# The last pair of token tiles takes its experts from one dense pass over the table instead of 256 gathers

## The chip, the core and the metric

One core of a Trainium2 chip. The metric is device time in microseconds of one launch, the median of the runs shown. TensorE (PE) multiplies, VectorE (DVE) and ScalarE (ACT) do the elementwise work, GpSimd (POOL) issues the gathers, SyncE (SP) issues plain loads and stores; all transfers run on the core's 16 DMA engines.

## What is computed

A decoder trunk of two layers on x of 512 tokens by 1024 channels, float32. Each layer adds a token mixer (attention, gated spatial mixing and a short convolution that share one input and one output projection) and then a retrieval of experts:

```python
q = (ht @ w_query).reshape(T, 8, 256)
s1 = einsum(q[..., :128], sub_keys[0]); s2 = einsum(q[..., 128:], sub_keys[1])
v1, i1 = top_k(s1, 16); v2, i2 = top_k(s2, 16)
sc, ci = top_k(v1[:, None] + v2[None, :], 16)
e_idx = i1[ci // 16] * 128 + i2[ci % 16]
gate = softmax(sc)
a = einsum(expert_u[e_idx], h2)        # one dot of 1024 per token and expert
x = x + einsum(gelu(a) * gate, expert_v[e_idx])
```

Each token has 8 heads with 16 experts each, 128 in all, out of 16,384 per layer. An expert's u and v lie side by side as one row of 8 KB of `uv`. A final RMSNorm ends the trunk.

## The kernel before

**Tiles, passes, slots.** The 512 tokens are four tiles of 128. The dense work goes in five passes: layer 0 with tile 0, tile 1 and tiles 2 and 3 together, layer 1 with tiles 0 and 1, then 2 and 3. The experts of one tile and layer are 128 slots, so there are 8 x 128 = 1024 slots in one sequence (`NSLOTS`). Slot n is expert number n mod 128 of each of the 128 tokens of its tile:

- POOL gathers 128 rows of 8 KB into one of nine places of `arena` by indirect DMA (line 848), once the slot nine before has been summed.
- VectorE forms the dots of the u halves with h (line 1558).
- ScalarE makes gelu, weight, and a diagonal matrix of the weights (lines 1090, 1094, 1102).
- TensorE multiplies the v halves by the diagonal and accumulates in two PSUM banks over the tile (line 1896). It does so in four quarter tiles of 64 by 64. A few slots (`on_vector`, line 346) are added to x by VectorE instead (`add_weighted`, line 1518).
- After a tile's last slot `add_experts` (line 1505) adds the banks to x.

**Order of the work.** Every engine runs its own program over the slots. Between slots it advances a generator of dense steps (`dense`, one per engine, 262 steps in the last pass) to the number that `due(n)` gives (line 342); ScalarE and VectorE use `due(n - 3)`, POOL `due(n - 8)`. `pace(p)` (line 324) says over which slots pass p is spread:

```python
return first_slot(p - 1), first_slot(p) - 20
```

So the dense work of the last pair (tiles 2 and 3 of layer 1) lies in slots 512 to 748. Its matmuls (lines 1574, 1656, 1783, 1822) are float32; transposes by TensorE are at lines 1726, 1749 and 1802. The weights come as units of 1 MB into three places `unit`, loaded by SP, each when the unit before it in its place has been used.

**Routing.** The top-k and the softmax of two heads at a time are a chunk: 26 parts on VectorE (`routing`, line 1146; one-hot products at lines 1249 to 1254). There are four chunks per tile and 32 in all. `route_at(r)` (line 359) gives the slot at which chunk r begins and how many parts it does per slot: mostly one part a slot, a chunk every 27 slots.

**The end.** `final(t)` on ScalarE, POOL and VectorE (lines 1061, 820, 1527) squares, takes the root and scales tile t; SP stores it. Tiles 0 and 1 go in the slots of the last pair, tiles 2 and 3 after the last slot.

Of the kernel before, what the change touches and what calls it, by code (L numbers as in the profile page):

```python
# [14 lines left out]
P = 128  # L15
# [24 lines left out]
P_STEP, PV_STEP, OUT_STEP, AT_STEP, ATT_TAIL = 2, 4, 5, 6, 7  # L40


def trunk_kernel(nc, x_d, norm1_g, w_in, b_forget, sgu_g, w_spatial, b_spatial, conv_w, mix_g, w_out,
# [103 lines left out]
    def unit_before(n):  # L147

        same = [m for m in range(n) if homes[m] == homes[n]]
        return units[same[-1]] if same else None  # L150

# [160 lines left out]
    NSLOTS = first_slot(NP)  # L312
# [11 lines left out]
    def pace(p):  # L324
        if p <= 2 and len(passes[1][1]) == 1:
# [4 lines left out]
            return (0, split) if p == 1 else (split, end)  # L330
        return first_slot(p - 1), first_slot(p) - 20

    def steps_done(n):
# [6 lines left out]
        return total + max(n + 1 - first_slot(NP - 1), 0)  # L340
# [31 lines left out]
    def routes(n):  # L372

        return [r for r in range(NSLOTS // CS) if 0 <= n - route_at(r)[0] < -(-route_parts(r) // route_at(r)[1])]

# [5 lines left out]
    def gates_no(r):  # L381

        return r + 1

# [4 lines left out]
    with ctx:  # L389
# [16 lines left out]
        mixC = sb("mixC", [P, CC, MT * P])  # L406
        gain = sb("gain", [P, D])
        scores = sb("scores", [P, 2, UNITS, KEYS])
        kT = sb("kT", [P, AC, T])
        v_nat = sb("v_nat", [P, TILES, AW])  # L410
        qT = sb("qT", [P, AC, MT * P])
        ug = sb("ug", [P, MT, 2 * GW])
# [3 lines left out]
        region = sb("region", [P, 2576])  # L416
# [7 lines left out]
        drs = sb("drs", [P, MI, P])  # L424
        keysT = sb("keysT", [P, 2, KEYS])
        wsp = sb("wsp", [P, GG, P])
        sgu_b = sb("sgu_b", [P, GW])
# [16 lines left out]
        def cut(region, at, shape):  # L444
# [4 lines left out]
            if len(shape) == 2:  # L449
                v = v.rearrange("p (a b) -> p a b", a=shape[0])  # L450
            return v, at + n
# [57 lines left out]
        fin, _ = cut(h_rows[:, 3 * D:], 0, [MT, D])  # L509
# [71 lines left out]
        s_st = [sem(f"stored{n}") for n in range(MT)]  # L581
# [77 lines left out]
        def all_steps(dense, last_norms):  # L659
            for p in range(NP):  # L660
                yield from dense(p)
            yield from last_norms(NP - 1)
# [10 lines left out]
        def _(sp):  # L673
# [69 lines left out]
            sp.wait_ge(s_h, 2 * first_seq[NP])  # L743
            sp.dma_start(gain[:], final_g.rearrange("(a d) -> a d", a=1).broadcast_to([P, D])).then_inc(s_gain, 16)
            for t in range(TILES):
                sp.wait_ge(s_out, t + 1)
                sp.dma_start(out_d[t * P:(t + 1) * P, :], fin[:, t % MT, :]).then_inc(s_st[t % MT], 16)
            for t in range(MT):
                sp.wait_ge(s_st[t], 16 * len(range(t, TILES, MT)))

        @block.gpsimd
        def _(pool):
# [72 lines left out]
            def last_norms(p):  # L825

                for t in range(TILES):
                    if t not in passes[p][1]:
                        yield from final(t)

            work, count = all_steps(dense, last_norms), [0]
            advance(work, steps_ahead(), count)
            for n in range(NSLOTS):
                advance(work, due(n - POOL_LAG) - count[0], count)
                seq, j = n // SLOTS, n % SLOTS
# [16 lines left out]
            for t in passes[NP - 1][1]:  # L852
                advance(final(t), 10 ** 6, count)

        @block.scalar
        def _(act):
# [203 lines left out]

            def final(t):
                act.wait_ge(s_xe, (L - 1) * TILES + t + 1)
# [3 lines left out]
            def last_norms(p):  # L1066
                for t in range(TILES):
                    if t not in passes[p][1]:
                        yield from final(t)

            act.wait_ge(s_setup, 10)
            nc.scalar.activation(junk16[:, 0:2], ones[:], ACT.Square)
            work, count = all_steps(dense, last_norms), [0]
# [870 lines left out]
```

## Time and profile before

| | |
|---|---|
| Runs | 2942.65, 2943.79, 2944.88 us; median 2943.79 |
| Profiled execution, span from first to last instruction | 2935.5 us, 8.3 under the median |
| Mean granted TensorE clock | 0.824 of 2.4 GHz |
| Busy | PE 2322.3 us (79%), DVE 2030.7 (69%), ACT 1344.2 (46%), POOL 1281.8 (44%) |
| Transfers | 1192.2 MB, mean 406 GB/s; gathers 1073.8 MB of them |
| Chain that ended last | DMA 44%, PE 28%, DVE 9%, ACT 9% |
| TensorE waits for the diagonal (line 1896) | 514.4 us |
| VectorE waits for a gather (line 1558) | 727.4 us |

The profiled execution is known by its span; its own whole time is not listed apart from the runs. The span has 40 slices, each digit of a row is a tenth; GB/s are what the 16 DMA engines moved. "Idle before" is how long an engine had nothing to do before an instruction, and the arrow names what it waited for. Matmuls overlap in the pipeline, so the spacing of starts, not the length of one, is what a matmul costs.

### The profile page before, as it was taken

The page shows a single profiled execution, that of the slowest core. Times are in us where ns is not written, and L with a number is a line of the kernel's source. Part 1 is how long each engine was busy: PE and PEld are TensorE (multiplying, and loading weights), DVE is VectorE, ACT ScalarE, POOL GpSimd, SP SyncE. Part 2 cuts the span into 40 slices and gives each one's busy share as a digit, 9 for nine tenths or more (in the row PEclk, how much of TensorE's full clock was granted, in tenths as well). Part 3 has the DMA queues.
Part 4 walks back from the last instruction along what each step waited for, and adds up shares of the span by engine and source line. Part 5 has one row for each costly group of instructions (what it writes and reads, how often), then busy time and mean ns, then how long its engine had stood idle before and what let it go on. Part 6 is the DMA issues. An engine that isn't in the chain of part 4 may idle for free.

```text
span 2935.5 us, 37444 instructions
## 1 busy us (share of the span) xinstructions
PE 2322.3 (79%) x12254; PEld 921.1 (31%) x12254; DVE 2030.7 (69%) x4798; ACT 1344.2 (46%) x3701; POOL 1281.8 (44%) x1063
## 2 busy tenths in 40 slices
PE   8889877888967987788976898888886676666665
PEld 7634344343512342242421343333341111111110
DVE  2778867886388657886458767787547777777544
ACT  2333634954344338734334435853444444444433
POOL 0334444444435434444335434454434555555553
PEclk9999788999968997888977998888996666666666
DMA  9799999999999999999999999999999999999997
GB/s 361 288 358 403 403 404 419 420 420 419 412 419 416 412 418 414 420 403 420 416 416 409 414 412 421 408 404 420 420 420 421 411 421 421 421 406 421 421 421 292
DMA packets 202346, 1192.22 MB, mean 406 GB/s; under 512 B 25384, under 2 KB 38184, under 8 KB 68520
## 3 DMA queue, kind: packets, MB, share of 16 engines
q0 software_dynamic: 147456, 1073.81, 88.6%
q1 hardware_dynamic: 54696, 116.03, 10.5%
q8 instruction: 96, 1.57, 0.2%
q14 instruction: 98, 0.80, 0.1%
HBM read 1187.67 MB, written 2.10 MB: 405 GB/s over the span
## 4 chain that ended last, share of the span: by engine, by line
DMA 44%; PE 28%; DVE 9%; ACT 9%; issue 6%; POOL 3%; SPq 0%; POOLq 0%; DVEq 0%; ACTq 0%
DMA arena<-in_uv,eidx 41%; PE acc L1896 11%; PE bank L1574 7%; DVE arena L1558 5%; PE bank L1822 4%; PE bank L1656 3%; POOL arena L848 3%; DMA unit<-in_w_in 2%; ACT L1090 2%; ACT L982 1%; ACT wts L1094 1%; ACT gelu L1090 1%; DMA unit<-in_w_query 1%; ACT diag L1102 1%; PE heads L1574 1%
## 5 line engine op out<-in xcount | busy, mean ns | idle before, releaser
L848 POOL DMA_INDIRECT arena<-in_uv,eidx x1024 | 1246.2, 1217 | 1455.1 <-PE acc L1896 1175.9
L1896 PE MATMUL acc<-arena,diag 64*64 64x512 f32 x7888 | 1370.5, 780 | 544.3 <-ACT diag L1102 514.4
L1558 DVE CUSTOM_DVE_ANT_0 arena<-arena,h 128x1024 f32<-128x1024 f32 x1024 | 1254.1, 1226 | 733.1 <-DMA arena<-in_uv,eidx 727.4
L1090 ACT ACTIVATE gelu<-dots,stat 128x1 f32<-128x1 f32 x1024 | 299.9, 293 | 1305.9 <-DVE dots L1558 1302.5
L1896 PEld LDWEIGHTS acc<-arena,diag 64*64 64x64 f32 x7888 | 246.9, 157 | 1349.9 <-ACT diag L1102 1185.5
L1102 ACT ACTIVATE diag<-identc,wts 128x64 f32<-128x64 f32 x986 | 343.0, 348 | 32.3
L1094 ACT ACTIVATE wts<-gelu,gate 128x1 f32<-128x1 f32 x1024 | 301.6, 295 | 33.4
L1822 PE MATMUL bank<-h,unit 128*128 128x256 f32 (+1 forms) x1024 | 230.4, 372 | 8.4 <-DMA unit<-in_w_query 8.4
L1822 PEld LDWEIGHTS bank<-h,unit 128*128 128x128 f32 x1024 | 171.8, 197 | 116.8 <-issue 91.8
L1574 PE MATMUL bank<-unit,h 128*128 128x512 f32 (+1 forms) x336 | 137.6, 541 | 0.0
L1656 PE MATMUL bank<-h,unit 128*128 128x256 f32 (+2 forms) x480 | 123.3, 404 | 0.0
L1090 ACT ACT_TABLE_LOAD x89 | 114.2, 1283 | 5.8 <-DVE dots L1558 4.2
L777 POOL TENSOR_TENSOR stat<-stat,neghalf 128x1 f32<-128x1 f32 (+5 forms) x23 | 32.3, 1403 | 190.9 <-DVE stat L1127 190.8
L1656 PEld LDWEIGHTS bank<-h,unit 128*128 128x128 f32 x480 | 81.8, 193 | 60.3 <-issue 40.5
L1574 PE MATMUL bank<-h,unit 128*128 128x256 f32 (+1 forms) x288 | 86.4, 444 | 12.3 <-DMA unit<-in_w_in 12.3
L1574 PEld LDWEIGHTS bank<-unit,h 128*128 128x128 f32 x336 | 58.7, 189 | 82.2 <-issue 79.6
L1558 DVE DVE_READ_ACCUMULATOR2_ANT dots<- 128x1 f32 x1024 | 84.1, 82 | 0.0
L982 ACT ACT_TABLE_LOAD x57 | 73.1, 1283 | 10.7 <-DVE stat L1430 9.9
L1574 PEld LDWEIGHTS bank<-h,unit 128*128 128x128 f32 x288 | 53.7, 197 | 59.5 <-issue 30.3
L873 ACT ACTIVATE region<-bank 128x512 f32<-128x512 f32 (+3 forms) x106 | 48.2, 457 | 32.3 <-PE bank L1656 13.0
L1574 PEld LDWEIGHTS heads<-v_nat,region 128*128 128x128 f32 x320 | 47.7, 220 | 41.8 <-issue 40.2
L1783 PE MATMUL bank<-unit,h 128*128 128x256 f32 x224 | 56.2, 392 | 1.4 <-DMA unit<-in_w_out 1.4
(218 smaller groups left out, 1753.1 us busy)
## 6 DMA issues: line engine op xcount, KB each, us to landing
unit<-in_w_in SPq DMA_DIRECT2D x36, 1024.0 KB, 20.9
unit<-in_w_query SPq DMA_DIRECT2D x35, 1024.0 KB, 12.4
arena<-in_uv,eidx POOLq DMA_INDIRECT x1024, 17.2
unit<-in_w_out SPq DMA_DIRECT2D x16, 1024.0 KB, 9.7
arena<-in_w_in SPq DMA_DIRECT2D x8, 1024.0 KB, 9.5
arena<-in_w_query SPq DMA_DIRECT2D x5, 1024.0 KB, 19.6
arena<-in_w_out SPq DMA_DIRECT2D x4, 1024.0 KB, 14.3
x<-in_x SPq DMA_DIRECT2D x4, 512.0 KB, 10.1
```

The costliest lines, as they stand in the source:

```text
L848: nc.gpsimd.indirect_dma_start(arena[:, n % NBUF, :], None, uv, bass.IndirectOffsetOnAxis(ap=eidx[:, seq % 2, j:j + 1], axis=0)).then_inc( ...
L873: is_free(nc.scalar.activation(dst, bank_view(b, dst.shape), func, scale=scale), p, *key)
L982: ins = nc.scalar.activation(prob[p][:, s % 2, 0:W], b[:, 0:W], ACT.Exp, bias=nmax[:, s % 2:s % 2 + 1], accum_out=rsum[:, i * H + h:i * H ...
L1090: nc.scalar.activation(gelu[:, group], dots[:, group], ACT.Gelu_apprx_tanh, scale=r2[:, seq:seq + 1]).then_inc(s_ge, GROUP)
L1094: nc.scalar.activation(wts[:, b + g:b + g + 1], gelu[:, b + g:b + g + 1], ACT.Copy, scale=gate[:, seq % 2, j + g:j + g + 1]).then_inc(s_wt, 1)
L1102: nc.scalar.activation(diag[:, (n + g) % NBUF, :], identc[:], ACT.Copy, scale=wts[:, b + g:b + g + 1]).then_inc(s_dg, 1)
L1558: V.tensor_tensor_reduce(out=uu, in0=uu, in1=h_nat[seq % 3], scale=1.0, scalar=0.0, op0=ALU.mult, op1=ALU.add, accum_out=dots[:, n % BODY: ...
L1574: return nc.tensor.matmul(out, lhsT, rhs, start=start, stop=stop)
L1656: ins = nc.tensor.matmul(b[:, j * width:(j + 1) * width], wc[:, col:col + P], h[:, c, :], start=start, stop=stop, skip_group_check=True)
L1783: ins = nc.tensor.matmul(bs[f][:, i * COLS:(i + 1) * COLS], hT[:, 2 * half + c, i * P:(i + 1) * P], w[:, c, f * COLS:(f + 1) * COLS], star ...
L1822: ins = nc.tensor.matmul(bs[k][:, j * N:(j + 1) * N], w[:, c, (2 * k + j) * P:(2 * k + j + 1) * P], hT[:, 2 * quarter + c, 0:N], start=(qu ...
L1896: ins = nc.tensor.matmul(acc[rows][cols * HALF:(cols + 1) * HALF, :], diag[own, n % NBUF, :], arena[own, n % NBUF, D + f * 512:D + (f + 1) ...
```

## The change

The last pair's 256 slots are gone: `NSLOTS` is 768. In their place all 16,384 experts of layer 1 are multiplied with the 256 tokens of the pair, in 128 blocks of 128 experts, and each product is weighted by a gate that is zero where the token didn't choose the expert. A block is loaded by SP in two halves of 512 KB, keys u into two places and values v into four, all in the room of `unit`. Per block j:

- TensorE turns the u half (8 transposes of 128 by 128), ScalarE copies it out in two parts, TensorE forms the dots with h for 256 tokens (8 matmuls of 256 columns), ScalarE takes the gelu, VectorE multiplies by the gates, TensorE adds the products with v to four PSUM banks (4 matmuls of 512 columns, summed over all blocks).
- Gates: the first key number i1, the second i2 and the softmax weight of the pair's choices are kept in `picked` and turned by TensorE. For 16 tokens at a time (a group) and 32 values of i1, VectorE builds one-hot matrices of i2 (128 wide) and of i1 times the weight (32 wide), and TensorE makes one matmul of 32 columns per token; ScalarE copies the result into a ring of 50 blocks. There are 4 x 16 = 64 groups: 16 ahead of the first block, the others in blocks 16 to 31, 48 to 63 and 80 to 95.

The dense work of the pair, its routing, and the routing of the tile before it move forward:

- `pace` gives pass 4 the 76 slots 512 to 588 (before, 236).
- Chunks 17 to 23 begin at slot 512 and every 9 slots, 3 parts a slot; chunks 24 to 31, those of the pair, at slot 592 and every 7, 4 parts a slot, and end at slot 648.
- From slot 649 (`BESIDE`) to 764 the pair's 149 steps are spread over the slots; whatever is left comes after. From 649 to 751 odd slots are summed by VectorE.
- All four final norms come after the pair, in places of `arena`.

Many buffers share room (`late`, `acts`, `layer_rows`), which changes no instruction. The core of the diff:

```diff
+MIX_SLOTS = 76
+PICK_LATE, PICK_PAIR = (9, 3), (7, 4)
+EIGHT = 8
+PART = 32
+RING_G = 50
+ACTS = 3
+U_PLACES, V_PLACES = 2, 4
...
-    NSLOTS = first_slot(NP)
+    PD = NP - 1
+    Q0 = first_seq[PD]
+    NT = len(passes[PD][1]) * P
+    JT = KEYS
+    NSLOTS = first_slot(PD)
...
+        if p == PD:
+            return first_slot(p - 1), first_slot(p - 1) + MIX_SLOTS
         return first_slot(p - 1), first_slot(p) - 20
...
     def on_vector(n):
 
+        if n >= BESIDE:
+            return n % 2 == 1 and n < NSLOTS - 16
...
+        if seq >= Q0:
+            return pace(PD)[1] + 4 + PICK_PAIR[0] * (r - Q0 * CHUNKS), PICK_PAIR[1]
+        if first_seq[PD - 1] * CHUNKS < r:
+            return first_slot(PD - 1) + PICK_LATE[0] * (r - first_seq[PD - 1] * CHUNKS - 1), PICK_LATE[1]
...
+    def group_at(e):
+
+        if e + PART >= JT or e % PART < PART - GROUPS:
+            return None
+        return GROUPS * (e // PART + 1) + e % PART - (PART - GROUPS)
...
+            for j in range(JT):
+                rows = slice(last_l * NE + j * P, last_l * NE + (j + 1) * P)
...
+                elif j >= U_PLACES:
+                    sp.wait_ge(s_tr, 2 * (j - U_PLACES + 1))
+                sp.dma_start(u_place[j % U_PLACES], uv[rows, 0:D]).then_inc(s_ul[j % U_PLACES], 16)
...
+                elif j >= V_PLACES:
+                    sp.wait_ge(s_v, j - V_PLACES + 1)
+                sp.dma_start(v_place[j % V_PLACES], uv[rows, D:2 * D]).then_inc(s_vl[j % V_PLACES], 16)
...
+                def dot_keys(e, half):
+                    pe.wait_ge(s_tc, 2 * e + half + 1)
+                    if half == 0:
+                        pe.wait_ge(s_gc, groups_before(e))
+                        if e:
+                            pe.wait_ge(s_ag, e)
+                    for c in range(4 * half, 4 * half + 4):
+                        ins = mm(heads[0][:, 0:NT], uT[:, c * P:(c + 1) * P], hT[:, c, 0:NT], c == 0, c == DC - 1)
...
+                def gate_columns(g, acts):
...
+                    for half in range(2):
+                        pe.wait_ge(s_hot, 2 * g + half + 1)
+                        for k in range(EIGHT):
+                            at = (half * EIGHT + k) * PART
+                            ins = mm(heads[0][:, at:at + PART], hot[half][:, k, :], hot_j[half][:, k, :], True, True)
+                        ins.then_inc(s_gm, 1)
+
+                def sum_values(e):
+                    pe.wait_ge(s_vl[e % V_PLACES], 16 * (e // V_PLACES + 1))
+                    pe.wait_ge(s_w, e + 1)
+                    for i in range(NT // P):
+                        for f in range(2):
+                            ins = nc.tensor.matmul(banks[2 * i + f][:], e_act[:, e % ACTS, i * P:(i + 1) * P],
+                                                   v_place[e % V_PLACES][:, f * 512:(f + 1) * 512],
+                                                   start=e == 0, stop=e == JT - 1, skip_group_check=True)
...
+                for e in range(JT + 1):
+                    for half in range(2):
+                        if e < JT:
+                            dot_keys(e, half)
+                        if e + 1 < JT:
+                            turn_keys(e + 1, half)
+                    if e:
+                        sum_values(e - 1)
+                    if group_at(e) is not None:
+                        gate_columns(group_at(e), e + 1)
+                    yield 1
```

ScalarE's and VectorE's parts of a block, and the one-hots:

```diff
+                for e in range(JT + 1):
+                    if e + 1 < JT:
+                        keys_turned(e + 1, 0)
+                    if e < JT:
+                        act.wait_ge(s_au, e + 1)
...
+                        nc.scalar.activation(e_act[:, e % ACTS, :], heads[0][:, 0:NT], ACT.Gelu_apprx_tanh).then_inc(s_ag, 1)
+                    if e + 1 < JT:
+                        keys_turned(e + 1, 1)
+                    if group_at(e) is not None:
+                        gate_columns(group_at(e))
+                    yield 1
...
+                        V.tensor_tensor(hot[half], iota_all.unsqueeze(1).broadcast_to([P, EIGHT, P]),
+                                        i2.broadcast_to([P, EIGHT, P]), ALU.is_equal)
+                        step(V.tensor_tensor(hot_j[half], iota_all[:, q * PART:(q + 1) * PART].unsqueeze(1)
+                                             .broadcast_to([P, EIGHT, PART]), i1.broadcast_to([P, EIGHT, PART]), ALU.is_equal))
+                        V.tensor_tensor(hot_j[half], hot_j[half], weight.broadcast_to([P, EIGHT, PART]),
+                                        ALU.mult).then_inc(s_hot, 1)
```

## Rows read from the trace of the kernel before

**Rows 1.** The page: span, granted clock and DMA share in 40 slices.
```profile
span 2935.5 us, 37444 instructions
...
PEclk9999788999968997888977998888996666666666
DMA  9799999999999999999999999999999999999997
```

**Rows 2.** Stretches: us, then PE, PEld, DVE, ACT, POOL busy, clock, DMA share, GB/s.
```profile
1573.00:1793.00 220.00, 187.03 (x968) 77.48 (x968) 157.60 (x388) 92.12 (x259) 94.69 (x78) 0.91 1.01 412
1793.00:1950.00 157.00, 130.17 (x701) 44.87 (x700) 126.74 (x310) 117.96 (x271) 70.77 (x59) 0.80 1.00 409
...
2596.00:2919.00 323.00, 220.00 (x1032) 35.98 (x1032) 198.12 (x413) 126.01 (x391) 176.23 (x123) 0.65 0.98 407
```

**Rows 3.** Waits, 2280 to 2900 us: total us, times, longest us.
```profile
DVE arena L1558 <- DMA arena<-in_uv,eidx: 186.7, 216, 2.2
```

**Rows 4.** Line 1558, four stretches from 0: count, then first and last start, us.
```profile
L1558 DVE CUSTOM_DVE_ANT_0 arena<-arena,h x513: 1202/1225/1471, 105.4 to 1573.4; 128x1024 f32<-128x1024 f32 x171
...
L1558 DVE CUSTOM_DVE_ANT_0 arena<-arena,h x589: 1202/1225/1471, 105.4 to 1792.7; 128x1024 f32<-128x1024 f32 x197
...
L1558 DVE CUSTOM_DVE_ANT_0 arena<-arena,h x650: 1202/1225/1471, 105.4 to 1950.1; 128x1024 f32<-128x1024 f32 x163
...
L1558 DVE CUSTOM_DVE_ANT_0 arena<-arena,h x1024: 1202/1225/1471, 105.4 to 2918.7; 128x1024 f32<-128x1024 f32 x171
```

**Rows 5.** Stretch of the old dense pass: all work, then line 1896 alone.
```profile
1573.50:2223.00 649.50, 546.66 (x2948) 228.80 (x2940) 452.15 (x1061) 321.25 (x864) 285.97 (x240) 0.88 1.01 414
...
1573.50:2223.00 649.50, 292.71 (x1888) 55.16 (x1880) 0.88 1.01 414
```

**Rows 6.** TensorE in order of time: start us, us, what; and its stretch.
```profile
2000.00:2020.00 20.00, 19.83 (x109) 10.77 (x108) 14.71 (x35) 6.55 (x21) 7.15 (x8) 1.00 1.01 418
...
2004.08 2.86 PE L1783 MATMUL bank<-unit,h 128*128 128x256 f32 x12
2006.87 1.09 PE L1896 MATMUL acc<-arena,diag 64*64 64x512 f32 x8
2007.89 1.13 PE L1783 MATMUL bank<-unit,h 128*128 128x256 f32 x4
2008.95 1.09 PE L1896 MATMUL acc<-arena,diag 64*64 64x512 f32 x8
```

**Rows 7.** TensorE in order of time, 36 to 46 us.
```profile
35.75 2.17 PE L1656 MATMUL bank<-h,arena 128*128 128x128 f32 x18
37.76 7.03 PE L1574 MATMUL bank<-arena,h 128*128 128x512 f32 x16
44.73 0.49 PE L1574 MATMUL bank<-kT,qT 64*128 64x128 f32 x2
```

**Rows 8.** TensorE in order of time, 62 to 64 us.
```profile
62.23 1.06 PE L1574 MATMUL acc<-region,wsp 128*128 128x64 f32 x8
63.12 0.28 PE L1726 MATMUL bank<-ident,region 128*128 128x128 f32 x1
```

**Rows 9.** Stretch with one routing chunk: line 1558 alone, then all work.
```profile
2344.20:2412.30 68.10, 33.65 (x55) 0.63 1.01 421
...
2344.20:2412.30 68.10, 47.87 (x220) 7.76 (x220) 50.38 (x125) 28.17 (x84) 35.96 (x27) 0.63 1.01 421
```

**Rows 10.** Groups by form, 1573.5 to 2273.5 us: busy us, mean ns of one.
```profile
L1249 DVE TENSOR_TENSOR onehot<-iota,small 128x512 f32<-128x512 f32 x16 | 11.0, 690 | 0.2
...
L1221 DVE TENSOR_TENSOR onehot<-small 128x256 f32<-128x256 f32 x16 | 6.9, 429 | 0.0
...
L873 ACT ACTIVATE region<-bank 128x512 f32<-128x512 f32 x17 | 9.9, 580 | 0.2 <-PE heads L1574 0.2
```

**Rows 11.** VectorE in order of time at the end.
```profile
2926.80 1.28 DVE L1536 SCALAR_TENSOR_TENSOR h<-x,stat,gain 128x1024 f32<-128x1024 f32 x1 [0.68 <-POOL stat L777]
...
2928.81 1.28 DVE L1536 SCALAR_TENSOR_TENSOR h<-x,stat,gain 128x1024 f32<-128x1024 f32 x1 [0.66 <-POOL stat L777]
```

More of the change, by code:

```diff
@@ L150, in unit_before, with last_in_ring @@
         return units[same[-1]] if same else None
+    def last_in_ring(k):
+        return units[max(n for n in range(len(units)) if homes[n] == ("ring", k))]
     def last_in_slot(k):
@@ L372, in routes @@
     def routes(n):
-        return [r for r in range(NSLOTS // CS) if 0 <= n - route_at(r)[0] < -(-route_parts(r) // route_at(r)[1])]
+        return [r for r in range(CHUNK_ALL) if 0 <= n - route_at(r)[0] < -(-route_parts(r) // route_at(r)[1])]
     def exp_slot(r):
@@ L508, in trunk_kernel @@
         o_att = ug
-        fin, _ = cut(h_rows[:, 3 * D:], 0, [MT, D])
+        fin = [arena[:, t, 0:D] for t in range(TILES)]
+        gain_out = arena[:, TILES, 0:D]
         sflat = small[:]
@@ L823, in final @@
                 yield from idle(5)
[L825 to L831, printed above, removed]
+            work, count = all_steps(dense), [0]
             advance(work, steps_ahead(), count)
@@ L851, in _ @@
             advance(work, 10 ** 6, count)
-            for t in passes[NP - 1][1]:
-                advance(final(t), 10 ** 6, count)
+            for t in range(TILES):
+                advance(final(t), 10 ** 6, [0])
         @block.scalar
@@ L1063, in final @@
+            def final(t):
+                if t in passes[PD][1]:
+                    act.wait_ge(s_xd, 1)
+                else:
+                    act.wait_ge(s_xe, (L - 1) * TILES + t + 1)
+                    act.wait_ge(s_w, JT)
                 square(x[:, t, :], junk, ssf[:, t:t + 1])
                 yield from idle(8)
[L1066 to L1069, printed above, removed]
             act.wait_ge(s_setup, 10)
@@ L1072, in _ @@
             nc.scalar.activation(junk16[:, 0:2], ones[:], ACT.Square)
-            work, count = all_steps(dense, last_norms), [0]
+            work, count = all_steps(dense), [0]
+            pair, paired = pair_experts(PD), [0]
             advance(work, steps_ahead(), count)
@@ L1141, in take_gates @@
                 step(V.reciprocal(dn[:, lo:hi], dn[:, lo:hi]))
-                V.tensor_tensor(gate[:, seq % 2, c * CS + lo * K:c * CS + hi * K].rearrange("p (h k) -> p h k", h=hi - lo),
+                cols = slice(c * CS + lo * K, c * CS + hi * K)
+                dst = gate[:, seq % 2, cols] if seq < Q0 else picked[:, seq - Q0, 2, cols]
+                V.tensor_tensor(dst.rearrange("p (h k) -> p h k", h=hi - lo),
                                 top[:, lo:hi, :], dn[:, lo:hi].unsqueeze(2).broadcast_to([P, hi - lo, K]),
@@ L1253, in expert_numbers @@
                     yield 1
+                    if half == 1 and seq >= Q0:
+                        V.tensor_reduce(ep, oh, AX.X, ALU.add).then_inc(s_idx, n)
+                        yield 1
+                        return
                     step(V.tensor_reduce(ep, oh, AX.X, ALU.add))
@@ L1546, in _ @@
+            work, count = all_steps(dense), [0]
+            pair, paired = pair_experts(PD), [0]
             advance(work, steps_ahead(), count)
@@ L1564, in _ @@
                     add_experts(seq - 1, tile_of[seq - 1])
+                advance(pair, pair_due(n) - paired[0], paired)
             assert all(next(r, None) is None for r in plan.values())
-            add_experts(NSLOTS // SLOTS - 1, tile_of[-1])
+            add_experts(Q0 - 1, tile_of[Q0 - 1])
+            advance(pair, 10 ** 6, paired)
             advance(work, 10 ** 6, count)
-            for t in passes[NP - 1][1]:
-                advance(final(t), 10 ** 6, count)
+            for t in range(TILES):
+                advance(final(t), 10 ** 6, [0])
         @block.tensor
@@ L1879, in _ @@
             keep_clock(WARM_START)
-            work, count = all_steps(dense, no_norms), [0]
+            work, count = all_steps(dense), [0]
+            pair, paired = pair_experts(PD), [0]
             advance(work, steps_ahead(), count)
```

259 lines of the change are left out of this document (214 added, 45 removed).

## The prediction

> **What bounds the kernel now.** I read the page first, then stretches, then waits, then single runs of instructions. The page's slices [rows 1] show the DMA share at nine tenths in nearly every slice and TensorE's granted clock falling to 0.6 in the last ten: transfers never rest, TensorE does. The stretches say the same in numbers [rows 2]: 407 to 412 GB/s and a DMA share near 1, VectorE and ScalarE well under full; TensorE is at 187 of 220 us while a layer's dense work runs and at 220 of 323 us, clock 0.65, once only gathers are left. In that late part VectorE's dot waits for the landed gather in nearly every slot [rows 3]. So a slot (one gather of 128 rows of 8 KB, 1 MB) costs its bytes: the dots of slots 512, 588 and 649 start at 1573.4, 1792.7 and 1950.1 us and the last at 2918.7 [rows 4], so 2.89 us a slot with weight loads beside it and 2.58 without. From slot 649 to the last dot are 969 us, 374 slots of 2.59.
>
> **What the change does to the bytes.** 256 gathers of 1.05 MB go, 128 blocks of 1.05 MB come: 134 MB less, worth 134/0.415, about 323 us, if bytes stay the bound. That is the whole possible gain, and its cover is TensorE, which now gets the work. I price that engine by runs in which it hardly waited, at full clock.
>
> **Prices on TensorE at granted clock 1.0.** The stretch of rows 6 is busy for 19.8 of 20 us with a granted clock of 1.00 (2.4 GHz). A float32 matmul here is two instructions. Twelve with 256 columns take 2.79 us to the next start and four take 1.06 [rows 6]: 0.216 us each, plus 0.19 for the change from the gather's quarter tiles. Sixteen with 512 columns take 6.97 us, 0.436 each; eighteen with 128 columns take 2.01 us, 0.112 each [rows 7]. Eight with 64 columns still take 0.89 us, 0.111 each [rows 8]: below 128 columns the load of 128 weight columns sets the price. A gather slot takes 1.02 us from start to start [rows 6], 1.2 with the change of tiles.
> Per block of the table: 8 transposes, one instruction each, at 0.112 (0.9 us); 8 dots of 256 columns, 16 instructions at 0.216 (3.46 us); 4 value matmuls of 512 columns, 8 at 0.436 (3.48 us). That is 7.85 us, and 128 blocks are 1005 us. Gates: 64 groups of 16 matmuls with 32 columns, 32 instructions each. No row has 32 columns; below it is bounded by its streaming share of the 128-column row (0.028 each, 57 us in all), above by the 64-column row (0.111, 227 us in all). I take the upper end, because 64 and 128 columns cost the same. That is 3.6 us a group.
> The Trainium skill would have it otherwise. Its page "TensorE: Matmul & The Clock Gate", section "Back-to-back issue gap", gives a sustained roofline of about 81 ns a matmul at 128 columns and 131 ns at 512, because weight loads overlap. By that page alone the gates would cost 166 us and the values 134 us, not 227 and 446. The trace disagrees for float32 full tiles: 112 and 436 ns [rows 7].
>
> **Part 1, up to slot 512: nothing.** Same code, 1573.5 us [rows 4]. New tile places cost no instruction.
>
> **Part 2, slots 512 to 588: the dense work of the last pair in 76 slots instead of 236.** TensorE was busy 546.7 us in the old 236 slots, 292.7 of them for gathers [rows 5]: 254 us of dense work at a clock of 0.88, about 240 at full clock by the prices above. Plus 76 slots at 1.2: 331 us, against 219 before. The bytes (76 MB and 27 MB of weights) need 250 us and are now hidden. VectorE carries 7 chunks of routing in the same slots: a chunk is 50.4 - 33.7 = 16.7 us busy [rows 9], 18.2 with the gaps between dependent steps; with 76 dots at 1.15 and some 40 us of dense work, 255 us. Three engines are now within a quarter of each other and hand over inside each attention head, where ScalarE had slots to spare. I add 24 us of waits: **355 us**. Bounds: 331 with none, 420 if each of the 16 heads waits 5 us.
>
> **Part 3, slots 588 to 649: routing of the last 8 chunks, 4 parts a slot.** Before, these spread over 256 slots and were hidden by DMA. Now 8 x 18.2 + 61 x 1.15 = 216 us of VectorE, plus 6 us for the five slots without routing that run at DMA's pace: **222 us** against 157. Bounds 200 (some routing done ahead) and 245. TensorE has 73 us of work here and nothing to fill the rest.
>
> **Part 4, from slot 649: blocks beside 119 gathers.** Slots and pair steps are interleaved in program order on each engine, odd slots going to VectorE up to 752, which leaves 67 for TensorE.
> - Start: inverse-rms row, scaling of h, turning of picks, 10 us by dependent operations of 0.6 to 2.5 us.
> - First 16 groups, before any block. VectorE builds one-hots: per group two of 1024 elements and four of 256. By 0.69 us for 512 and 0.43 for 256 [rows 10], 1024 elements are 1.21, so 4.2 us a group. 16 of them, 10 dots at 1.15 and 5 weighted sums at 1.28 (as the 1024 elements of rows 11) give 85 us; TensorE's 16 x (3.6 + 0.9 for ScalarE's copy) is 72, hidden. **85**.
> - 128 blocks: **1005**. ScalarE's two copies (0.58 each [rows 10]), the gelu and VectorE's product lie beside 3.5-us stretches of TensorE and are hidden by the order in which halves alternate. If that cover went, about 1.5 us a block.
> - 48 groups inside: 3.6 and 0.7 for the copy that frees their PSUM bank before the next dots: **206**. VectorE's 4.2 us fit in the 12 us of such a block.
> - 62 gather slots on TensorE: 62 x 1.2 = **74**.
> - After a group ScalarE is queued behind the gate copy, so the next slot's gelu, weight and diagonal start only when TensorE is done. Three small operations, each under the 0.58 of rows 10, are 1 to 1.7 us with their handovers; some 24 such tensor slots at 1.5 us: **37**.
> Sum 10 + 85 + 1005 + 206 + 74 + 37 = **1417 us**. DMA needs only 119 + 128 MB, about 620 us, so block loads and gathers are both on time. SP's new queue holds nothing but blocks until the end; it waits for TensorE's transposes and sums of two and four blocks before, 20 us ahead of need. POOL's gathers issue as buffers come free; late ones cost nothing.
>
> **Part 5, the end.** Four sums of 0.7 us, then four final norms, 2.0 us from one to the next [rows 11], instead of two, and the last store: 17.5 us after TensorE's last matmul, against 12.5.
>
> **Sum.** 1573.5 + 355 + 222 + 1417 + 17.5 = 3585 us of span. The profiled span, 2935.5, lies 8.3 under the median 2943.79 of the three runs; the same is added: 3593, given as **3595 us**, 22% slower.
>
> **Rivals.**
> - *Bytes decide, and it is faster.* The place is the stretch from slot 649; the price is 323 us of transfers saved, giving 2944 - 323 = 2621 us if parts 2 and 3 hide too. With parts 2 and 3 paid as above it is even only when part 4 takes 1345 - 577 = 768 us (before, slots 512 to the last dot took 1345), 5.2 us a block with everything in it after the first groups. For it: TensorE sits at clock 0.65 late in the old kernel, and quarter-tile matmuls overlap (8 in 1.02 us). Against it: the full-tile rows 6 and 7 give 7.85 us a block before anything else. Chance 0.02. The skill's roofline above is this rival's best case for TensorE: about 600 us less, which would give some 3000 us and still be slower.
> - *TensorE is granted 1.2 GHz in part of part 4.* The late stretches [rows 2] had a mean of 0.65 (mostly the lower of its two levels, 1.2 and 2.4 GHz) where TensorE paused in every slot, and 0.91 where it paused less. If waits keep it at 0.85 on average, 1322 us of blocks, groups and slots become 1555: 3830 us. Against it: TensorE is queued almost without gaps there. Chance 0.10.
> - *The squeezed parts cost more.* Lags of 3 slots on ScalarE and VectorE and 8 on POOL now span 10 and 27 dense steps, so each norm's chain may be waited for. Then parts 2 and 3 reach their upper bounds, 420 + 245, and slot waits in part 4 double: +125, 3720 us. Chance 0.15.
> - *Small matmuls and handovers are cheaper.* Gates at their lower bound (-170), or no waits at all in parts 2 to 4 (-24, -22, -37, -43): near 3455 us. Chance 0.12.
> - *The blocks are not read as said* (fewer than 256 new loads of 0.5 MB): 0.01.
>
> **How the numbers follow.** The forecast keeps 0.60, its own range 3530 to 3670. I reach down to the cheap case and up past the squeezed one, leaving out most of the clock case: 3450 to 3740. A measurement of this kernel can tell 0.2%, about 6 us, from no change. Only the first rival can be faster, and only a narrow strip of it would lie within 0.2%: faster 0.015, same 0.005, slower 0.98.
>
> **What would show it.** Dots of slot 512 still near 1573; slot 588 near 1928, 649 near 2150; TensorE over 90% busy at clock near 1 from there; 8 transposes in about 0.9 us, eight value instructions in 3.5; DMA well under full; the last block some 1417 us after slot 649. It is wrong if part 4 is under 1250 or over 1560 us, if 32-column instructions are spaced under 0.1 us, or if the releaser of TensorE's waits in part 4 is a DMA.

## The result, and the profile after

| | before | after | forecast |
|---|---|---|---|
| Median, us | 2943.28 (2942.65 to 2944.88) | 3738.05 (3735.01 to 3739.48) | 3595 (3450 to 3740) |
| Span of the profiled execution, us | 2935.5 | 3736.9 | 3585 |
| Mean granted clock | 0.824 | 0.853 | near 1 from slot 649 |

The ratio is 1.2702 (95% interval 1.2684 to 1.272): 27% slower, 143 us over the forecast. The time is inside the range by 2 us and outside the likeliest case's own range of 3530 to 3670. All times here are medians of undisturbed executions; two executions in a slower state are left out, one of the wide kernel at 10,108 us and one of the two with `PICK_PAIR = (13, 2)` in float32 at 3870 us.

The page of the kernel after (busy shares, then the slices that answer to [rows 1], then the transfers and the chain that ended last by engine):

```profile
span 3736.9 us, 44622 instructions
PE 3236.8 (87%) x15936; PEld 1880.5 (50%) x15944; DVE 2073.4 (55%) x4823; ACT 1323.4 (35%) x3361; POOL 915.4 (24%) x808
...
PE   9798789886977878699895489999999999999997
...
PEclk9897889887998989697895556988898889888998
DMA  8899999999999999976788742643464445434662
...
DMA packets 202372, 1058.47 MB, mean 283 GB/s; under 512 B 25384, under 2 KB 38184, under 8 KB 101288
...
PE 41%; DVE 6%; ACT 1%; issue 1%; DMA 0%; POOL 0%; POOLq 0%; ACTq 0%; DVEq 0%
```

The transfers fell by 134 MB as intended, and DMA, 44% of the chain before, is now 0% of it. A slice is 93 us. In slices 25 to 39 TensorE is at nine tenths and DMA at two to six tenths. But the clock row is not at 9 there: it shows 5, 5, 5 and 6 in slices 22 to 25 and 8 or 9 after them.

The dots' line in four stretches from 0 (count, durations, first and last start), as in [rows 4]:

```profile
L1758 DVE CUSTOM_DVE_ANT_0 arena<-arena,h x513: 1202/1225/1299, 107.8 to 1580.1; 128x1024 f32<-128x1024 f32 x171
...
L1758 DVE CUSTOM_DVE_ANT_0 arena<-arena,h x589: 1202/1225/1299, 107.8 to 1925.3; 128x1024 f32<-128x1024 f32 x197
...
L1758 DVE CUSTOM_DVE_ANT_0 arena<-arena,h x650: 1202/1224/1299, 107.8 to 2163.4; 128x1024 f32<-128x1024 f32 x163
...
L1758 DVE CUSTOM_DVE_ANT_0 arena<-arena,h x768: 1202/1224/1299, 107.8 to 3715.0; 128x1024 f32<-128x1024 f32 x192
```

So the parts are 1580.1, then 345.2, 238.1, and from slot 649 to TensorE's last matmul (3719.8) 1556. The same stretches, columns as in [rows 2], with part 4 cut where the first 16 groups end:

```profile
1580.00:1925.00 345.00, 312.54 (x1511) 181.96 (x1508) 255.90 (x729) 163.47 (x358) 81.44 (x73) 0.86 0.76 284
1925.00:2163.00 238.00, 135.68 (x642) 35.87 (x640) 210.50 (x661) 88.03 (x232) 82.31 (x67) 0.59 0.80 295
2163.00:2301.00 138.00, 119.35 (x551) 106.14 (x547) 82.28 (x122) 18.37 (x48) 12.48 (x13) 0.52 0.28 99
2301.00:3719.00 1418.00, 1351.15 (x6157) 933.85 (x6161) 425.39 (x688) 314.09 (x746) 98.16 (x102) 0.91 0.48 169
```

The third row is where the forecast broke first. TensorE is busy for 119 of 138 us at a clock of 0.52, almost all of it at the lower level, 1.2 GHz. TensorE in order of time shows it, first a group of gates before the blocks, then a block with a group, then the end of a block without one:

```profile
2251.63 7.03 PE L1776 MATMUL heads<-onehot,h 128*128 128x32 f32 x32 [0.69 <-ACT late L1185]
...
2543.33 3.65 PE L1776 MATMUL heads<-onehot,h 128*128 128x32 f32 x32
2548.68 1.98 PE L2181 MATMUL acc<-arena,diag 64*64 64x512 f32 x8 [1.70 <-ACT diag L1251]
2550.59 3.78 PE L1776 MATMUL heads<-h,gain 128*128 128x256 f32 x8
2554.16 0.74 PE L2099 MATMUL heads<-ident,unit 128*128 128x128 f32 x4
2554.74 1.89 PE L1776 MATMUL heads<-h,gain 128*128 128x256 f32 x8
...
3683.81 1.89 PE L1776 MATMUL heads<-h,gain 128*128 128x256 f32 x8
3685.54 0.60 PE L2099 MATMUL heads<-ident,unit 128*128 128x128 f32 x4
3685.98 3.60 PE L2132 MATMUL bank<-unit,acts 128*128 128x512 f32 x8
3689.41 1.89 PE L1776 MATMUL heads<-h,gain 128*128 128x256 f32 x8
```

At full clock a group is 3.65 us, as priced; in the first 16 it is 7.03, and 16 x 3.4 is 54 us. After a later group the next eight dots take 3.78 us and not 1.89: the clock has fallen to its lower level, and at 2554.74 eight dots take 1.89 again. A block without a group is 2 x (1.73 + 0.44) + 3.43 = 7.8 us from start to start, against 7.85 forecast.

### The profile page after: what moved, and what is told of

Read it like the earlier page. It is cut to its first block and busy times, and to the rows that moved or that the text cites. A ratio compares the mean times of both kernels' runs of the same rounds, so it can differ in the third digit from the quotient of the medians.

```text
span 3736.9 us, 44622 instructions
## 1 busy us (share of the span) xinstructions
PE 3236.8 (87%) x15936; PEld 1880.5 (50%) x15944; DVE 2073.4 (55%) x4823; ACT 1323.4 (35%) x3361; POOL 915.4 (24%) x808
## 5 line engine op out<-in xcount | busy, mean ns | idle before, releaser
L950 POOL DMA_INDIRECT arena<-in_uv,eidx x768 | 880.7, 1147 | 2548.2 <-DVE x L1681 1254.8
L2181 PE MATMUL acc<-arena,diag 64*64 64x512 f32 x5424 | 921.7, 766 | 383.7 <-ACT diag L1251 352.4
L1758 DVE CUSTOM_DVE_ANT_0 arena<-arena,h 128x1024 f32<-128x1024 f32 x768 | 937.2, 1222 | 394.5 <-DMA arena<-in_uv,eidx 379.0
L1776 PE MATMUL heads<-h,gain 128*128 128x256 f32 x2048 | 566.8, 426 | 21.0 <-issue 20.9
L1776 PEld LDWEIGHTS heads<-h,gain 128*128 128x128 f32 x2048 | 422.3, 215 | 167.9 <-issue 110.5
L2132 PE MATMUL bank<-unit,acts 128*128 128x512 f32 x1024 | 460.5, 592 | 0.0
L1776 PEld LDWEIGHTS heads<-onehot,h 128*128 128x128 f32 x2048 | 290.0, 227 | 40.1 <-issue 31.0
L1776 PE MATMUL heads<-onehot,h 128*128 128x32 f32 x2048 | 288.6, 306 | 7.6 <-ACT late L1185 7.6
L2132 PEld LDWEIGHTS bank<-unit,acts 128*128 128x128 f32 x1024 | 184.7, 190 | 184.2 <-issue 184.1
L1715 DVE TENSOR_TENSOR h<-acts,layer_rows 128x1024 f32<-128x1024 f32 x128 | 156.4, 1222 | 195.7 <-PE heads L1776 195.4
```

Source lines behind the costliest of these rows:

```text
L950: nc.gpsimd.indirect_dma_start(arena[:, n % NBUF, :], None, uv, bass.IndirectOffsetOnAxis(ap=eidx[:, seq % 2, j:j + 1], axis=0)).then_inc( ...
L1715: V.tensor_tensor(hot[half], iota_all.unsqueeze(1).broadcast_to([P, EIGHT, P]), i2.broadcast_to([P, EIGHT, P]), ALU.is_equal)
L1758: V.tensor_tensor_reduce(out=uu, in0=uu, in1=h_of(seq), scale=1.0, scalar=0.0, op0=ALU.mult, op1=ALU.add, accum_out=dots[:, n % BODY:n % B ...
L1776: return nc.tensor.matmul(out, lhsT, rhs, start=start, stop=stop)
L2132: ins = nc.tensor.matmul(banks[2 * i + f][:], e_act[:, e % ACTS, i * P:(i + 1) * P], v_place[e % V_PLACES][:, f * 512:(f + 1) * 512], star ...
L2181: ins = nc.tensor.matmul(acc[rows][cols * HALF:(cols + 1) * HALF, :], diag[own, n % NBUF, :], arena[own, n % NBUF, D + f * 512:D + (f + 1) ...
```

## The experiments

Three accounts of the miss were tried. The clock: the stream of gate matmuls, 32 columns each against 128 weight columns, goes with a lower clock. The loads: block loads hold TensorE. The squeeze: parts 2 and 3 cost more than forecast. The letters in the recorded expectations are those of each run alone. The kernel before, run beside each, was between 2941 and 2943 us.

**Wider gate matmuls** (`WIDE = 4`). A token's matmul streams the one-hot columns of the next three tokens too, against its own weights; those tokens' own matmuls then write over the extra columns, so results and the count of instructions stay. It never goes past a half group of eight tokens: five of its matmuls have 128 columns, the last three 96, 64 and 32, which is 104 on average.

```diff
-at = (half * EIGHT + k) * PART
-ins = mm(heads[0][:, at:at + PART], hot[half][:, k, :], hot_j[half][:, k, :], True, True)
+at, n = (half * EIGHT + k) * PART, min(WIDE, EIGHT - k) * PART
+ins = mm(heads[0][:, at:at + n], hot[half][:, k, :],
+         onehot[:, at:at + n], True, True)
```

> Every gate matmul of the changed kernel streams up to 128 columns instead of 32 (the surplus lands where the next token's matmul overwrites it, so the result stays). The changed kernel's trace has a granted clock of 0.50 all through the first 16 groups, 6.8 us each, and falls for some 3 us behind each later group. Theory A, the clock falls because the gate matmuls stream little: the clock stays near 1.0, a group takes 3.65 us, the first groups give back 50 us and the blocks 60 to 90 us, total 3600 to 3630 us. Rival B, it falls because TensorE waits for ScalarE's copy and the diagonal between groups: nothing changes, 3738 within 15 us. Rival C, the price of a group follows its columns: slower than 3738.

3611.5 us, ratio 1.2281 (1.2256 to 1.2305). TensorE in order of time, then two stretches (columns as in [rows 2]):

```profile
2178.11 3.76 PE L1777 MATMUL heads<-onehot,h 128*128 128x128 f32 x32 [0.69 <-ACT late L1186]
2184.11 5.36 PE L1777 MATMUL heads<-onehot,h 128*128 128x128 f32 x32 [2.24 <-DVE onehot L1720]
...
2507.16 3.65 PE L1777 MATMUL heads<-onehot,h 128*128 128x128 f32 x32
2512.51 1.40 PE L2183 MATMUL acc<-arena,diag 64*64 64x512 f32 x8 [1.70 <-ACT diag L1252]
...
2158.00:2259.00 101.00, 77.47 (x572) 67.00 (x565) 83.01 (x126) 18.87 (x48) 17.42 (x13) 0.89 0.40 143
2259.00:3589.00 1330.00, 1263.85 (x6136) 880.37 (x6134) 421.62 (x683) 312.77 (x743) 96.58 (x100) 0.98 0.51 179
```

Over three times the columns at the same price, and the clock rises from 0.52 to 0.89 and from 0.91 to 0.98. The first 16 groups now follow VectorE (83 of 101 us), as the forecast had it. These 127 us are most of the 143 us by which the forecast was missed.

**Half that width** (`WIDE = 2`: seven matmuls of eight have 64 columns, the last 32).

> The gate matmuls stream 64 columns instead of 32 (changed kernel) or 128 (the wide run). The price at full clock is the same 0.112 us. If the clock follows the share of time in which columns stream, the total lies between 3611 and 3738; near 3738 if it needs more than 64, near 3611 if 64 do.

3697.9 us, ratio 1.2567 (1.2542 to 1.2593). TensorE in order of time, and the stretch of the first groups:

```profile
2206.68 7.03 PE L1777 MATMUL heads<-onehot,h 128*128 128x64 f32 x32 [0.69 <-ACT late L1186]
...
2160.00:2301.00 141.00, 121.80 (x559) 108.89 (x559) 84.13 (x126) 19.13 (x50) 13.86 (x13) 0.52 0.28 102
```

With 64 columns the first groups stay at the lower level, and the blocks come up half way, to 0.95. Where a group follows the one before it, the pause is 0.69 us in all three kernels, and the wide kernel has longer ones besides, up to 2.24 us, for VectorE; so pauses did not make the difference, and the columns did. The Trainium skill ("TensorE: Matmul & The Clock Gate", section "HAM oscillation — how this bites in real kernels") ties the lower clock to idle gaps between matmuls. By that rule the wide kernel, with the longer pauses, should have had no higher clock than the other two; these rows (0.89 against 0.52 and 0.52) show another cause beside it.

**Block loads of almost nothing.** 16 of 1024 columns are loaded, so the other 1008 channels of each block's keys and values are left out.

```diff
-sp.dma_start(u_place[j % U_PLACES], uv[rows, 0:D]).then_inc(s_ul[j % U_PLACES], 16)
+sp.dma_start(u_place[j % U_PLACES][:, 0:16], uv[rows, 0:16]).then_inc(s_ul[j % U_PLACES], 16)
```

(and the same for the values)

> The block loads carry 16 of 1024 columns of u and of v (the dense part then multiplies what the places held, so this part of the result is left out); every instruction and wait of the engines stays. If TensorE is the bound of the stretch from slot 649, 3738 within 15 us. Rival, the block loads or their contention with gathers hold it: over 100 us faster.

3736.4 us, against 3738. Stretch of the blocks:

```profile
2310.00:3719.00 1409.00, 1343.14 (x6120) 926.16 (x6120) 421.74 (x681) 312.75 (x743) 96.78 (x100) 0.91 0.22 77
```

77 GB/s in place of 169, and TensorE and its clock are as before. Block loads do not hold it.

**Half the value matmuls.** The right 512 channels of the pair's dense sums are left out (`for f in range(1)`).

> Half of the value matmuls are left out (the right 512 channels of the experts' sum for the pair). By the price of 0.436 us an instruction, 4 x 128 x 0.436 = 223 us less if nothing but TensorE bounds a block, so 3515 us, or somewhat more if the clock falls oftener with less streaming. Rival, the chain over ScalarE and VectorE is just behind: less than 110 us come back.

3535.8 us, 202 less than the changed kernel; 512 instructions at 0.436 are 223. Stretch of the blocks:

```profile
2310.00:3523.00 1213.00, 1114.10 (x5614) 823.17 (x5613) 423.44 (x682) 312.78 (x743) 100.81 (x100) 0.91 0.57 195
```

TensorE stands still for 99 us here against 67 with all values: some of what was hidden beside the longer stretches shows. The price holds within 10%.

**The squeeze alone**, on the kernel before: dense work of the last pair in 76 slots, chunks 17 to 23 (the routing of the tiles before it) every 9 slots as in the change, all 1024 gathers kept (`MIX_SLOTS = 76`). The pair's own routing stays where it was, so part 3 isn't in this run.

```diff
+        if p == NP - 1:
+            return first_slot(p - 1), first_slot(p - 1) + MIX_SLOTS
         return first_slot(p - 1), first_slot(p) - 20
...
+        if first_seq[NP - 2] * CHUNKS < r < first_seq[NP - 1] * CHUNKS:
+            return first_slot(NP - 2) + PICK_LATE[0] * (r - first_seq[NP - 2] * CHUNKS - 1), PICK_LATE[1]
```

> The kernel before, all 1024 slots gathered, with one part of the change: the last pair's dense work in 76 slots and the chunks of routing before it every 9 slots. In the changed kernel those slots took 345 us where their bytes need 250, so transfers idle for about 95 us. Theory: 2943 + 95 = 3038 us, range 3020 to 3070, since lost transfer time is not made up. Rival, gathers catch up later because the later slots are freed of dense work: 2943 to 2970 us.

3057.8 us, ratio 1.0398 (1.0377 to 1.0419). The dots' line, and the two stretches:

```profile
L1568 DVE CUSTOM_DVE_ANT_0 arena<-arena,h x589: 1204/1225/1465, 107.7 to 1926.5; 128x1024 f32<-128x1024 f32 x197
...
L1568 DVE CUSTOM_DVE_ANT_0 arena<-arena,h x749: 1204/1225/1465, 107.7 to 2341.0; 128x1024 f32<-128x1024 f32 x188
...
1581.00:1926.60 345.60, 317.22 (x1525) 184.66 (x1522) 255.78 (x729) 164.41 (x361) 85.14 (x74) 0.86 0.77 285
1926.60:2341.00 414.40, 291.86 (x1432) 61.02 (x1435) 200.35 (x325) 157.87 (x505) 230.71 (x166) 0.68 0.99 408
```

Slots 512 to 588 take 345.6 us here and 345.2 in the changed kernel: part 2 is a cost of the squeeze and nothing else. Slot 588 starts 134 us later than in the kernel before, 126 of them from these slots, and the end comes 116 us later: only 18 are made up, because the next stretch is at 408 GB/s again. The squeeze is a real cost, but the forecast had it (355 us), so it doesn't explain the miss.

**Less squeeze** (wide gates, `MIX_SLOTS = 150` for 76).

> The run with wide gate matmuls, the dense work of the last pair in 150 slots instead of 76. Theory, a slot moved ahead of the blocks costs its bytes (2.8 us) and beside them TensorE's 1.2 us and a wait in every second slot: slots 512 to 662 take about 420 us, the blocks have 74 gathers fewer beside them and give back 55 to 75 us, so 3611 + 20 = 3630 us, range 3610 to 3660. Rival, the squeeze into 76 slots was the harm: below 3580.

3659.1 us, 48 worse than with 76 slots. The total is within its expectation, but not its working: from slot 512 to slot 662 it took 478 us, where 420 was expected. The dots of slots 512, 588 and 662 start at 1581.6, 1846.0 and 2059.4 us, and the two stretches between them are:

```profile
1581.60:1846.00 264.40, 219.92 (x1074) 95.40 (x1070) 236.73 (x687) 138.10 (x317) 89.66 (x76) 0.85 0.87 343
1846.00:2059.40 213.40, 196.00 (x1180) 108.82 (x1174) 111.34 (x198) 102.14 (x290) 84.69 (x77) 0.98 1.01 412
```

The second is at the pace of its bytes, 2.88 us a slot. The excess is in the first, 3.48 us a slot, where the seven chunks 17 to 23 are still packed three parts to a slot and VectorE is busy for 237 of 264 us. That this routing holds those slots is read from the stretch; no run moves it alone. In this kernel, then, moving slots ahead of the blocks gained nothing: there a slot costs at least its bytes, while beside the blocks TensorE pays 1.2 us and a wait.

**Routing of the pair in half the parts per slot** (wide gates, `PICK_PAIR = (13, 2)` for `(7, 4)`).

> The run with wide gate matmuls, with the pair's routing at 2 parts a slot over 104 slots instead of 4 parts over 56. In the changed kernel slots 588 to 649 took 238 us, VectorE busy 88%. Theory, VectorE bound them: 109 slots now run at DMA's pace, 2.6 us, 283 us in all, and 48 gathers fewer lie beside the blocks, which is worth 35 to 60 us: 3611 within 15 us. Rival, routing that is packed costs more than VectorE's busy time by its waits: under 3580.

3627.7 us, 16 over the wide kernel, from a single execution, so there is no ratio; it is just above the 3611 within 15 that was expected. Part 3 is VectorE's work, and spreading it wins nothing that can be seen here.

**Cheaper products.** If the price per instruction is the cause, bfloat16, with one instruction in place of two, must move the time most. The last pair's keys, h, gelu, gates, one-hots and values become bfloat16, sums stay float32; this lowers the precision of the last pair's dense products. Wide gates, 90 slots, `PICK_PAIR = (13, 2)`, three places for values instead of four, ScalarE casting the values.

```diff
-ins = mm(heads[0][:, 0:NT], uT[:, c * P:(c + 1) * P], hT[:, c, 0:NT], c == 0, c == DC - 1)
+ins = mm(heads[0][:, 0:NT], uT[:, c * P:(c + 1) * P], hT16[:, c, :], c == 0, c == DC - 1)
...
+nc.scalar.activation(v16[e % 2], v_place[e % V_PLACES], ACT.Copy).then_inc(s_vc, 1)
```

> The run with wide gate matmuls, and the pair's dense products in bfloat16: ScalarE's copy of the turned keys, h, the gelu, the gates' one-hots and a copy of each value block that ScalarE makes (1 more operation of 1024 elements a block) are bfloat16, sums stay float32; the dense work ahead gets 90 slots and the pair's routing 2 parts a slot. If the instruction prices of TensorE are what makes the changed kernel slow, a block falls from 7.8 us to about 2.7 (8 transposes 0.9, 8 single dots 0.9, 4 single value matmuls 0.9) and ScalarE (2.7 us a block) or VectorE (4.2 us a group) is next: the stretch of blocks takes 500 to 650 us, total 2750 to 2900 us, under the kernel before. Rival, the dense pass is held by its hand-overs or its loads, not by TensorE's prices: over 3000 us.

2984.3 us, ratio 1.0138 (1.0108 to 1.0168): 627 less than the wide float32 kernel, yet neither range holds. Several things change at once here, but more slots ahead and `PICK_PAIR = (13, 2)` each made the float32 kernel slower (48 and 16 us), so the gain is put down to the products. TensorE and ScalarE in order of time, and a stretch:

```profile
2742.64 0.61 PE L1792 MATMUL heads<-h,gain 128*128 128x256 bf16 x4
...
2745.79 0.91 PE L1792 MATMUL heads<-onehot,h 128*128 128x128 bf16 x16
...
2745.62 1.05 ACT L1221 ACTIVATE unit<-unit 128x1024 bf16<-128x1024 f32 x1
...
2700.00:2800.00 100.00, 70.03 (x614) 49.90 (x623) 75.33 (x125) 58.07 (x121) 10.34 (x8) 0.98 0.79 282
```

A group of gates is 0.91 us in place of 3.65. No engine is full now (TensorE 70 of 100 us).

**The cast by VectorE in blocks without a group**, to shorten ScalarE's turn.

> The bfloat16 run took 723 us from slot 711 to the last dot; in a block with a group ScalarE ran in a ring of 4.9 us (copy, gelu, copy, value copy, gate copy) and TensorE waited for it. Here VectorE makes the value copy in the 80 blocks without a group, and ScalarE makes it behind the gate copy in the other 48. Theory, ScalarE's ring was the bound: blocks without a group fall to 2.5 to 2.8 us, those with one to VectorE's 4.2 us of one-hots and its share of slots, 4.9 or a little less: 90 to 150 us less, 2835 to 2895 us, below the kernel before. Rival, block loads bound it (0.5 MB pieces, 280 GB/s in that run): over 2950 us.

2975.1 us, ratio 1.0114 (1.0096 to 1.0133): 9 us less, which the intervals don't separate. VectorE and TensorE in order of time:

```profile
2701.89 0.69 DVE L1754 CAST unit<-unit 128x1024 bf16<-128x1024 f32 x1 [2.57 <-DMA unit<-in_uv]
...
2704.66 0.63 PE L2126 MATMUL heads<-ident,unit 128*128 128x128 f32 x4 [2.63 <-issue]
```

Now the cast waits 2.57 us for the load of its block: with two blocks of keys and three of values in flight the loads are late. The rival of this run held.

**Deeper loads** (`U_PLACES, V_PLACES = 4, 5` for 2, 3; the room comes from the gates' ring, kept in bfloat16).

> The run with split value copies gained only 9 us: its blocks wait for their loads (a transpose 2.6 to 2.9 us, VectorE's copy 2.6 us) while transfers run at 283 GB/s, because only two key halves and three value halves have room. Here the gate ring is bfloat16 and the room it frees holds two more of each. Theory, the depth of the loads was the bound: blocks without a group fall from some 5 us to 2.6 to 3.2, those with one stay near 5; total 2770 to 2870 us, below the kernel before. Rival, the order of the engines within a block is the bound and the waits only look like loads: over 2940 us.

2921.0 us, ratio 0.9935 (0.9921 to 0.9949), the first below the kernel before. TensorE over one block, and a stretch:

```profile
2510.70 1.03 PE L2164 MATMUL bank<-unit,acts 128*128 128x512 bf16 x4
2511.57 0.60 PE L1807 MATMUL heads<-h,gain 128*128 128x256 bf16 x4
2512.00 0.60 PE L2130 MATMUL heads<-ident,late 128*128 128x128 f32 x4
2512.44 0.60 PE L1807 MATMUL heads<-h,gain 128*128 128x256 bf16 x4
2513.38 0.63 PE L2130 MATMUL heads<-ident,late 128*128 128x128 f32 x4 [0.34 <-ACT gain L1201]
2513.84 1.03 PE L2164 MATMUL bank<-unit,acts 128*128 128x512 bf16 x4
...
2600.00:2700.00 100.00, 77.83 (x610) 53.26 (x617) 58.34 (x103) 51.18 (x110) 9.47 (x8) 0.98 0.87 330
```

A block without a group is 3.14 us, 330 GB/s against 282. It missed its expectation by 51 us: each block holds a wait of 0.34 us for ScalarE's copy, and blocks with a group cost more than TensorE's busy time. One such block, in the same trace:

```profile
2607.34 0.91 PE L1807 MATMUL heads<-onehot,h 128*128 128x128 bf16 x16
2609.04 0.60 PE L1807 MATMUL heads<-h,gain 128*128 128x256 bf16 x4 [0.79 <-issue]
...
2612.18 0.91 PE L1807 MATMUL heads<-onehot,h 128*128 128x128 bf16 x16
```

It is 4.84 us long, and TensorE is busy for 3.71 of them. It stands still for 0.79 us until ScalarE's gate copy (2608.35, 0.60 us) is out, for which the program makes the next dots wait, and for 0.34 us before the second transposes; VectorE is busy for 4.13 us.

**One-hots from bfloat16 operands**, to halve VectorE's time in the first groups.

> The run with deeper loads, with the one-hots made from bfloat16 operands too (key numbers, picks and weights). There a product of 256 bfloat16 elements takes VectorE 0.29 us, of float32 ones 0.42, and a block with a group takes 4.85 us against 3.14 without. Theory, VectorE's one-hots (4.2 us a group) hold the groups: at the bfloat16 rate a group takes 2.6 to 3.0 us on VectorE and the 64 groups give back 0.7 to 1.2 us each, 45 to 75 us: 2850 to 2875 us. Rival, operands that are broadcast get no faster rate, or ScalarE's ring (gate copy, value copy) holds the block anyway: above 2905 us.

2916.65 us, ratio 0.9911 (0.9896 to 0.9925): the lowest of all, some 26 us under the kernel before, though its interval overlaps that of the run before it, and the rival held: the products with a broadcast operand took as long as before. Whether faster one-hots would help therefore stays untested. Groups of line and form on VectorE (busy, mean ns):

```profile
L1748 DVE TENSOR_TENSOR h<-gain,layer_rows 128x1024 bf16<-128x1024 bf16 x128 | 156.0, 1219 | 22.3 <-PE heads L1812 21.0
...
L1768 DVE TENSOR_TENSOR acts<-acts,late 128x256 bf16<-128x256 bf16 x128 | 37.1, 290 | 145.1 <-ACT acts L1234 131.5
```

**The same with 120 slots of dense work** (for 90).

> The same, with the dense work ahead in 120 slots instead of 90. Measured, a slot more there costs 1.85 us (341 us for 76 slots, 367 for 90, 478 for 150); beside a bfloat16 block a gather costs about 2.3 us on average (3.2 where TensorE sums it). 30 slots moved from the one to the other: 10 to 20 us less than the run before it. Rival, the last gathers were free beside blocks bound by other engines: 0 to 50 us more.

2921.9 us, ratio 0.9936 (0.9923 to 0.9948), 5 us worse, where 10 to 20 less was expected; its rival held. The squeeze is no longer worth loosening.

## Why the prediction was right or wrong

| Part | forecast | measured | difference |
|---|---|---|---|
| to slot 512 | 1573.5 | 1580.1 | +7 |
| 2, squeezed dense work | 355 | 345.2 | -10 |
| 3, routing | 222 | 238.1 | +16 |
| 4, start and first 16 groups | 95 | 150.7 | +56 |
| 4, blocks, groups, slots, waits | 1322 | 1406 | +84 |
| 5, end | 17.5 | 17.1 | 0 |

**The direction and its reason: right.** That bytes would stop deciding and TensorE would take over was read from [rows 6, 7, 8]. Loads of a sixty-fourth of their size moved nothing, so the 323 us of saved transfers are worth nothing in float32; in the bfloat16 kernels, whose blocks are 3 to 5 us, load depth counts again.

**The prices: right.** A block is 7.8 us against 7.85. The gate group, bounded by 0.9 and 3.6 us, measured 3.65 at full clock: the upper end, taken because 64 and 128 columns cost the same, was the right choice. The sustained roofline weighed in the prediction, 81 and 131 ns (the Trainium skill, "TensorE: Matmul & The Clock Gate", section "Back-to-back issue gap"), does not hold for float32: 32 instructions of 32, 64 or up to 128 columns take 3.65 to 3.76 us at full clock, 0.11 each. It doesn't hold for the bfloat16 values either, whose four instructions of 512 columns take 0.87 us to the next start, 0.22 each.

**The step that failed: "at granted clock 1.0" in part 4.** The sum let TensorE, once it had hardly a pause, run all of part 4 at 2.4 GHz. With gate matmuls of 32 columns it did not keep that clock. In the first groups TensorE's 72 us, said to be hidden behind VectorE's 85, became 16 x (7.03 + 0.69) = 124, the bound. Of the +56, the wide kernel shows 45 to be this (it takes 106 us for the same stretch, with VectorE the bound again); the other 11 are the start and VectorE's groups, a little over their terms. In the blocks each of 48 groups leaves the clock low for the next matmuls, 1.9 us in the dots alone and somewhat less where a pause covers it; +84 is 1.75 a group. Widening the stream to up to 128 columns at the same instruction price took out 80 us of these and gave 1325.5 us, where 1322 was forecast. That is shown by the three widths. Why narrow streams lower the clock is not shown.

**The clock rival: right in its kind, wrong in its cause and size.** It had waits lower the clock to 0.85 and 3830 us. The waits for the diagonal are what was forecast (41.7 us against 37), the clock from slot 649 was 0.52 and then 0.91, some 0.87 together, and part of the time at the lower level was spent on matmuls that the wait hides. I gave it 0.10 because "TensorE is queued almost without gaps there". Queued it was; the argument looked at gaps and not at what is streamed.

**The squeeze.** Its 355 us held (345), and the squeeze alone on the old kernel gives the same 345.6. Its terms held less well: TensorE was busy for 312.5 us, not 331, and stood still for 32, not 24. Part 3 came out 16 over, within its bounds: five of VectorE's dots there wait 18.4 us in all for gathers, where the forecast gave DMA's pace 6. The squeezed rival, which would have ended at 3720, came near the time by accident, not by its mechanism.

**The first part.** 7 us later with the same code. The squeeze alone has it too (1580.9 us), so the blocks aren't its cause; what is stays open.

**The range** reached 3740 through the squeezed rival. That the time fell inside is partly luck: the true cause, the clock, was mostly left out of it, and had it been as strong as that rival said, the range would have missed.

## What to carry to other kernels

When work moves from a full engine to one with idle time, price it at the new engine's own instruction rate from a row where that engine never waits, and compare per unit of work: here 2.59 us of DMA per gather against 7.85 us of TensorE per block is 1005 us for 128 blocks before anything else, against 663 for 256 gathers. Then ask at which clock that stream will run: float32 matmuls of 32 or 64 columns against 128 weight columns held TensorE at its lower level here although it was busy for 119 of 138 us, and where neighbouring columns are there to be streamed, widening costs no instruction time (it gave back 127 us here). The dense pass pays only when the price itself falls; with bfloat16 products it went from 27% slower to 0.9% faster, and by then the next bounds, depth of the loads and handovers with ScalarE, had been reached.

## What was not expected of the hardware

- Matmuls of 32 and 64 columns with 128 weight columns kept the granted clock at 0.52 while TensorE was busy for 119 to 122 of some 140 us. With up to 128 columns it was 0.89, at the same number of instructions.
- A VectorE operation on 1024 bfloat16 elements, one operand of which repeats each element 128 times, took 1.22 us, the same as in float32, while a contiguous product of 256 went from 0.425 to 0.29 us. The Trainium skill ("VectorE: DVE Perf Modes", section "What auto-detection actually checks") asks for 16-bit tensors with a step of one for its faster mode of two operands; the trace agrees.
- Casting 1024 float32 values to bfloat16 took 0.69 us on VectorE and 1.05 on ScalarE.

Open: why narrow streams go with a lower clock; whether the packed routing holds the first slots of the looser squeeze; and how much of a bfloat16 block with a group would go with ScalarE's gate copy out of TensorE's way.
